# Own panels spread evenly over the first twelve units, second unit behind the first two chunks, buffers released by halves

## What was changed

- The 20 own chunks stand behind the first twelve units as 2, 2, 2, 2, 2, 2, 2, 2, 1, 1, 0, 2 (before: 6 behind unit 0, one behind units 1 to 8, two behind 9 to 11).
- Up to unit 12 TensorE signals `half_done` when the first half of a split buffer has had its last use; ScalarE then fills that half and waits for `chunk_done` only for the second.
- ScalarE copies unit 0 out of PSUM unnormalized (`first_out`), so unit 1 takes the banks without the norm; VectorE multiplies the copy by the norm in place later.
- `square_sums` moves from in front of unit 1 to between its halves, and both halves now come before `turn_unit(0)` and the gate matmuls.
- In unit 0, x is waited for tile by tile, with the gate rank's matmuls between the tiles; an extra Copy runs first on ScalarE; square additions and `lo` alternate on VectorE; `query_out` of the first panel moves to unit 2; `lo(UP_C + 1)` moves whole behind the residual and norm work of the first feed-forward panels.

```diff
-_rest = [(g, kc) for g in range(1, 5) for kc in range(4)]
-AFTER = [[_rest.pop(0) for _ in range(2 if u == 0 or u > 8 else 1)] for u in range(UNIT0)]
+_rest = [(g, kc) for g in range(5) for kc in range(4)]
+AFTER = [[_rest.pop(0) for _ in range(n)] for n in (2, 2, 2, 2, 2, 2, 2, 2, 1, 1, 0, 2)]
...
+BY_HALF = UNIT_C[12]
...
@@ panel
+                if j == KC // 2 - 1 and c < BY_HALF:
+                    ins.then_inc(half_done, 1)
@@ unit_half
-            if u:
+            if u == 1:
+                pe.wait_ge(first_out, x + 1)
+            elif u:
                 pe.wait_ge(unit_read, 2 * u - 1 + x)
...
+                if x == 1 and k == KT // 2 - 1 and c < BY_HALF:
+                    ins.then_inc(half_done, 1)
@@ tensor, the first chunks
-            pe.wait_ge(xl_done, b)
             for k in range(a, b):
+                pe.wait_ge(xl_done, k + 1)
                 first_unit(k)
+                if k >= KC:
+                    gate_rank(k, k + 1)
...
-            elif b > KC:
-                gate_rank(a, b)
-        for kc in range(4):
-            own(0, kc)
...
-        square_sums()
         after(0)
         unit_half(1, 0)
+        square_sums()
+        unit_half(1, 1)
         pe.wait_ge(ms_done, 3)
         pe.wait_ge(consts_in, 16 * NCONST)
         turn_unit(0)
         gate(0)
         gate(1)
-        unit_half(1, 1)
+        after(1)
         gate(2)
         gate(3)
-        after(1)
         unit_half(2, 0)
@@ scalar, hi
-            if before is not None:
+            by_half = before is not None and before < BY_HALF
+            if by_half:
+                act.wait_ge(half_done, before + 1)
+            elif before is not None:
                 act.wait_ge(chunk_done, before + 1)
...
+                if by_half and n.start:
+                    act.wait_ge(chunk_done, before + 1)
                 act.activation(WH[part][:, n], RAW[slot][:, n], ACT.Copy).then_inc(hi_done, 2 // len(pieces(c)))
@@ scalar, start
+        own.mark(act.activation(SM[:, 38:39], GA[:, 0:1], ACT.Copy))
...
-        hi(1)
         squares(0)
         squares(1)
+        hi(1)
         squares(2)
+        squares(3)
         hi(2)
-        squares(3)
+        for x, t in enumerate(HALVES):
+            act.wait_ge(chunk_done, 1)
+            act.activation(KVF[0][:, t], UU[x][:, 0:t.stop - t.start], ACT.Copy).then_inc(first_out, 1)
         hi(3)
-        hi(4)
-        hi(5)
-        hi(6)
...
-        hi(7)
@@ vector
+        add_squares(1)
         lo(1)
-        add_squares(1)
         add_squares(2)
         lo(2)
         add_squares(3)
         lo(3)
-        lo(4)
...
-        lo(5)
-        lo(6)
...
-            unit_out(0, x)
-            if x == 0:
-                lo(7)
+            dve.wait_ge(first_out, x + 1)
+            dve.wait_ge(rn_done, 2 + x)
+            dve.tensor_tensor(KVF[0][:, t], KVF[0][:, t], RN[:, t], ALU.mult).then_inc(unit_read, 1)
...
-        query_out(QA[:, :], 0)
...
+            if u == 2:
+                query_out(QA[:, :], 0)
...
-        lo(UP_C + 1, first_panels)
+        residual(0)
+        residual(1)
+        ffn_in(0)
+        residual(2)
+        ffn_in_low(0)
+        ffn_in(1)
+        lo(UP_C + 1)
```

More of the change, by code:

```diff
@@ L68 @@
 EARLY_N = [sum(len(EARLY.get(i, ())) for i in range(h + 1)) for h in range(HEADS)]
-_rest = [(g, kc) for g in range(1, 5) for kc in range(4)]
-AFTER = [[_rest.pop(0) for _ in range(2 if u == 0 or u > 8 else 1)] for u in range(UNIT0)]
+_rest = [(g, kc) for g in range(5) for kc in range(4)]
+AFTER = [[_rest.pop(0) for _ in range(n)] for n in (2, 2, 2, 2, 2, 2, 2, 2, 1, 1, 0, 2)]
 ORDER = []
 for _u in range(UNITS):
-    ORDER += [("unit", _u, 0)] + ([("own", 0, kc) for kc in range(4)] if _u == 0 else [])
-    ORDER += [("own", g, kc) for g, kc in (AFTER[_u] if _u < UNIT0 else [])]
+    ORDER += [("unit", _u, 0)] + [("own", g, kc) for g, kc in (AFTER[_u] if _u < UNIT0 else [])]
     if _u >= UNIT0 and _u % 2 == 0:
@@ L372, in build @@
     x_free, hi_done, lo_done, chunk_done, half_a = sem("x_free"), sem("hi_done"), sem("lo_done"), sem("chunk_done"), sem("half_a")
+    half_done, first_out = sem("half_done"), sem("first_out")
     za_high, ws_high, ws_mask, ws_done, za_ones = [sem(n) for n in ("za_high", "ws_high", "ws_mask", "ws_done", "za_ones")]
@@ L662, in first_unit @@
                     ins.then_inc(half_a if x == 0 else chunk_done, 1)
+            if k == KT // 2 - 1:
+                ins.then_inc(half_done, 1)
         def gate_rank(a, b):
@@ L671, in gate_rank @@
                     ins = pe.matmul(MB[x][0:6 * RANK, 0:n], w, XL[:, k, t], start=False, stop=k == KT - 1)
-            ins.then_inc(za_done, 1)
+            if b % KC == 0:
+                ins.then_inc(za_done, 1)
         def square_sums():
```

## What the kernel has to compute

```python
def hybrid_layer(x, ...):
    xn = rms_norm(x, g_attn_norm)
    proj = xn @ w_in
    qa, ka, va, ga, za, qb, kb, vb = jnp.split(proj, ...)
    log_a = jax.nn.log_sigmoid((za @ w_gate_up + b_gate)) / GLA_TAU
    o_a, s_a = gla_recurrence(qa, ka, va, log_a, gla_s0)
    ...
    h = x + jnp.concatenate([o_a, o_b], axis=-1) @ w_out
    f, conv_new = conv_ffn(rms_norm(h, g_ffn_norm), conv_s0, w_up, w_conv, b_conv, w_down)
    return h + f, s_a, k_buf, v_buf, conv_new
```

## Baseline

| | |
|---|---|
| time, median of 3 runs | 950.21 us (950.05 to 955.82) |
| profiled execution, its own time | 948.4 us |
| span of its slowest core (cores 942.0 to 946.6) | 946.6 us |
| PE busy | 911.9 us (96%) |
| DVE busy | 600.6 us (63%) |
| ACT busy | 547.0 us (58%) |
| DMA, mean rate | 254 GB/s |

### Profiler output for the unedited kernel

The page is one execution under the profiler, slowest core; times in us unless marked ns, Lnnn a source line. Parts: engine busy times, 40 slices in busy tenths (PEclk is TensorE's granted clock), DMA queues, the critical chain, the costliest instruction groups (busy, mean ns, idle before and its releaser), DMA issues.

```text
span 946.6 us, 13602 instructions; the slowest of 8 cores (942.0 to 946.6 us)
## 1 busy us (share of the span) xinstructions
PE 911.9 (96%) x5533; PEld 690.0 (73%) x5533; DVE 600.6 (63%) x624; ACT 547.0 (58%) x692; POOL 86.9 (9%) x132
## 2 busy tenths in 40 slices
PE   4899999999999999999999999999999999999996
PEld 4678988998889988888879756666666666656553
DVE  5885653443342333435252479999898898887886
ACT  5747643433232333424242479998888888777775
POOL 0000000000101110100100002220101001011111
PEclk9999999999999999999999999999999999999999
DMA  9699957388975255365476897999999999999992
GB/s 277 226 261 248 271 168 237 115 258 225 227 203 166 93 219 201 118 224 176 141 229 207 266 336 238 340 343 345 335 341 340 345 337 341 340 344 333 344 341 77
DMA packets 34227, 240.90 MB, mean 254 GB/s; under 512 B 5048, under 2 KB 5208, under 8 KB 8232
## 3 DMA queue, kind: packets, MB, share of 16 engines
q1 hardware_dynamic: 30692, 227.81, 74.8%
q0 software_dynamic: 3472, 12.21, 4.4%
HBM read 237.63 MB, written 19.12 MB: 271 GB/s over the span
## 4 chain that ended last, share of the span: by engine, by line
PE 77%; DMA 13%; DVE 6%; ACT 2%; issue 1%; SPq 1%; ACTq 0%; DVEq 0%
DMA w_raw<-in_w_up 7%; PE unit_b L508 5%; PE unit_a L508 5%; PE unit_b L509 5%; PE unit_b L510 5%; PE unit_a L509 5%; PE unit_a L510 5%; DMA w_raw<-in_w_down 4%; PE unit_a L487 3%; PE unit_a L488 3%; PE unit_a L489 3%; PE unit_b L487 3%; PE unit_b L488 3%; PE unit_b L489 3%; DVE w_low L1322 2%; DMA w_raw<-in_w_own 2%
## 5 line engine op out<-in xcount | busy, mean ns | idle before, releaser
L1322 DVE TENSOR_TENSOR w_low<-w_raw,w_high 128x1024 fp32r<-128x1024 f32 (+1 forms) x270 | 447.5, 1694 | 74.5 <-ACT w_high L976 74.4
L976 ACT ACTIVATE w_high<-w_raw 128x1024 fp32r<-128x1024 f32 (+1 forms) x270 | 377.4, 1434 | 192.8 <-PE unit_b L510 127.7
L508 PE MATMUL unit_a<-x_parts,w_high 128*128 128x260 f32 x400 | 114.7, 287 | 1.6 <-DVE w_low L1322 1.6
L508 PE MATMUL unit_b<-x_parts,w_high 128*128 128x258 f32 x400 | 115.3, 288 | 0.0
L509 PE MATMUL unit_a<-x_parts,w_high 128*128 128x260 f32 x400 | 113.6, 284 | 0.0
L509 PE MATMUL unit_b<-x_parts,w_high 128*128 128x258 f32 x400 | 113.6, 284 | 0.0
L510 PE MATMUL unit_a<-x_parts,w_low 128*128 128x260 f32 x400 | 113.0, 282 | 0.0
L510 PE MATMUL unit_b<-x_parts,w_low 128*128 128x258 f32 x400 | 112.3, 281 | 0.0
L1341 DVE TENSOR_TENSOR unit<-unit_b,inv_rms 128x258 f32<-128x258 f32 x27 | 11.5, 427 | 156.2 <-PE unit_b L510 156.1
L508 PEld LDWEIGHTS unit_a<-x_parts,w_high 128*128 128x128 f32 x400 | 75.6, 189 | 6.4 <-issue 5.1
L508 PEld LDWEIGHTS unit_b<-x_parts,w_high 128*128 128x128 f32 x400 | 75.2, 188 | 1.8 <-issue 1.6
(11 more groups left out here) (356 smaller groups left out, 1436.7 us busy)
## 6 DMA issues: line engine op xcount, KB each, us to landing
w_raw<-in_w_up SPq DMA_DIRECT2D x88, 1024.0 KB, 20.2
w_raw<-in_w_down SPq DMA_DIRECT2D x44, 1024.0 KB, 31.8
w_raw<-in_w_units SPq DMA_DIRECT2D x27, 1024.0 KB, 7.5
w_raw<-in_w_own SPq DMA_DIRECT2D x20, 1024.0 KB, 7.4
w_raw<-in_w_out SPq DMA_DIRECT2D x12, 1024.0 KB, 5.6
out_k_moved<-in_cache_k SPq DMA_DIRECT2D x14, 584.0 KB, 10.3
out_v_moved<-in_cache_v SPq DMA_DIRECT2D x14, 584.0 KB, 13.6
w_raw<-in_w_out_late SPq DMA_DIRECT2D x4, 1024.0 KB, 5.7
```

Source lines behind the costliest of these rows:

```text
L508: pe.matmul(out, WH[s][:, w], XH[:, k, t], start=k == 0, stop=False)
L976: act.activation(WH[part][:, n], RAW[slot][:, n], ACT.Copy).then_inc(hi_done, 2 // len(pieces(c)))
L1322: dve.tensor_tensor(WL[part][:, n], RAW[slot][:, n], WH[part][:, n].bitcast(F32), ALU.subtract).then_inc(lo_done, 2 // len(pieces(c)))
```

## A guess before measuring

It took PE, waiting up to about 75 us for weights split by ScalarE and VectorE, as the bound. Gaps of 8.3 us instead of 4.5, less some 0.5 us, gave 950.2 + 3.3 = 953.5 us, range 945.5 to 957.

## Timing with the edit

Slower: a run takes 2.0% more time than it did.

| kernel | time, median | ratio to the kernel before (95% interval) |
|---|---|---|
| changed, first measurement (4 executions) | 970.16 us (969.24 to 971.65) against 950.13 | 1.0205 (1.0175 to 1.0235) |
| changed, measured again on another chip | 952.05 us against 949.92 | 1.0016 (1.0005 to 1.0028) |
| changed, measured again on one more chip | 956.64 us against 954.82 | 1.0023 (1.0011 to 1.0035) |

In each of the four executions of the first row two to six of the eight cores had a mean granted TensorE clock of about 0.96 (full speed is 1.00), in the profiled one because they ran for 160 to 180 us at 0.81. The same came to some executions of the kernel before. The times are medians of all executions; the ratios of the second and third row leave out those in which a core had a mean clock under 0.97, which is why they are not exactly the quotients of the times.

The account below looks back on a forecast made before the run.

Parts of the forecast that it names:

- the sum: Whole kernel: 3.8 us lost in PE gaps, some 0.5 us back at the feed-forward start, 950.2 + 3.3 = 953.5 us.
- the matrix work is the same in total: Whole kernel: the change leaves PE's total matrix work the same; nothing counted for ScalarE's early Copy or unit 0's finer waits.
- The gaps of the new order: PE waits: second own chunk 0.9 us, second unit 1.8, first gate matmul 3.3, two own chunks behind it 0.6 and 1.7.
- The sum of the gaps: PE up to about 75 us: 8.3 us of gaps instead of 4.5, so 3.8 us lost.
- The four gaps that the forecast started from: PE timeline before the change, up to about 75 us: 1.24, 1.51, 0.85 and 0.92 us, 4.5 us together.
- The forecast's fifth new gap: PE in front of the second late own chunk behind the gate: a wait of 1.7 us.
- The start of the feed-forward stage: Start of the feed-forward stage, freed by the change: some 0.5 us back, by estimate.
- That gains and losses up to 75 us reach the end nearly whole: Everything after about 75 us hangs on PE, so time won or lost before then reaches the kernel's end nearly whole.

## Review

### Why the prediction was wrong

It said 953.5 us, 945.5 to 957; the measurement was 970.16 us. **The main cause of those 970.16 us is a lowered TensorE clock on two to six cores in each of its four executions: a mean of about 0.96, in the profiled one from 160 to 180 us at 0.81.** There the four cores that were hit end at 965.8 to 969.8 us, the four others at 947.9 to 949.5 us. In the later runs it does not go with the change. The same kernel, measured again beside the kernel before, took 952.05 against 949.92 us on one chip and 956.64 against 954.82 us on another; a core with a mean clock under 0.97 came to 4 of 25 of its executions, and to 9 of 59 of the kernel before on three chips. What lowers the clock, and why all four executions of the first measurement met it while three of four of the kernel before there took 949.5 to 950.2 us, stays open. That the two together, this kernel on the chip of that measurement, are more prone to it is not excluded: which chip that was is not known.

The step that failed is the sum. It was made of idle gaps, with "the matrix work is the same in total", that is, with PE at one clock throughout: a lower clock was put at nothing without a reason. The runs showed in its place 17 to 21 us lost on the cores that ran at 0.81, by the place of their first feed-forward product (572.9 to 576.4 us against 554.9 to 556.2 us on the other four).

For what the change itself does, 3.3 us more were forecast and about 1.5 us on one chip and 2.2 us on the other came, by the ratios. The direction was right. The size was not, as the points below show: errors of both signs partly cancel, so that 952.05 and 956.64 us lie in the stated range is in part luck.

- The gaps of the new order. Forecast were 0.9, 1.8, 3.3 and 0.6 us; core 2 of the first profile has 1.11, 1.59, 3.31 and 0.54 us. VectorE's alternating square additions and low parts (2.3 us each) set the first two, and the gate operands, made behind the norm with no half unit to cover them, set the third. The second and third hold on all eight cores (1.40 to 1.60 and 3.28 to 3.32 us). The first and fourth hang on the core: 0 to 1.5 us and 0 to 0.55 us.
- The sum of the gaps. Forecast were 8.3 us instead of 4.5. Added up over all waits of PE from its first product to 85 us, the cores of the kernel before idle 3.3 to 6.1 us (mean 4.6), those of the changed kernel in its second measurement 5.1 to 7.1 us (mean 6.4): 1.8 us more and not 3.8. The four gaps that the forecast started from are those of one core, and the third of them stands behind the six own chunks, not among them. The forecast's fifth new gap, 1.7 us in front of the second own chunk behind the gate, came on no core of the changed kernel's profiles (no wait there over 0.3 us).
- A missing term, the half clock. Behind the 3.31 us gap the granted clock falls to 0.50 (1.2 GHz), and the own chunk that follows takes 4.0 to 5.2 us on the cores of the changed kernel's profiles instead of 2.74 us. On all eight cores of the first profile the window from 60 to 66 us reads 0.50 to 0.72. With the gap filled it reads 1.00 on all of them, unit 2 starts 4.3 us earlier on core 4 (65.36 us against 69.70), and the kernel takes 0.9982 of the time before instead of 1.0016. The Trainium skill ("TensorE: Matmul & The Clock Gate", Part 1) says that TensorE's default is the lower of its two clocks and that activity releases it; the trace agrees in that the clock is low behind the wait and rises with the products going on, which start 0.43 us apart in the own panel at 0.50 and 0.23 us at 1.00.
- The half clock is neither all loss nor all new. It hides the forecast fifth gap: on core 2 of the first profile the chunk that starts at 61.06 us would end at 63.80 us at full clock, while VectorE begins the next chunk's low part at 63.92 us and needs about 1.2 us for its first half. By this estimate PE would have waited some 1.3 us there; in its place the chunk takes 4.41 us, 1.7 us more than 2.74. And in the profile of the kernel before three of the eight cores (0, 2 and 6, with waits of 1.9 to 2.3 us in front of unit 1) read 0.72 to 0.87 in the same window.

The rows for both: VectorE on core 2 of the first changed profile, and the window of 60 to 66 us on core 2 of the kernel before (0.72 is the clock).

```profile
63.92 4.62 DVE L1340 TENSOR_TENSOR w_low<-w_raw,w_high 128x1024 fp32r<-128x1024 f32 x4
```

```profile
60.00:66.00 6.00, 6.00 (x39) 6.00 (x38) 5.57 (x10) 2.56 (x4) 0.00 (x0) 0.72 1.21 271
```

- The start of the feed-forward stage. Forecast was 0.5 us back; between the first score product and the first feed-forward product the cores of the kernel before need 273.1 us each and those of the changed one, measured again, 271.9 to 272.1, so 1.1 us comes back. VectorE no longer splits half a chunk ahead of the first residual.

The timeline of PE of the kernel before, core 4, has there:

```profile
552.69 0.47 PE L542 MATMUL turn<-constants,residual 70*128 70x70 f32 x4 [1.11 <-DVE residual L1604]
...
554.65 0.45 PE L487 MATMUL unit_a<-w_high,ffn_in_high 128*70 128x512 f32 x1 [0.55 <-DVE ffn_in_low L1614]
```

and that of the changed kernel, measured again, core 4, no longer has the 1.11 us in front of the first product; a wait of 0.36 us stands behind it:

```profile
556.17 0.45 PE L492 MATMUL unit_a<-w_high,ffn_in_high 128*70 128x512 f32 x1 [0.56 <-DVE ffn_in_low L1629]
...
559.76 0.47 PE L553 MATMUL misc<-constants,residual 70*128 70x70 f32 x4 [0.36 <-DVE residual L1619]
```

- That gains and losses up to 75 us reach the end nearly whole. The first feed-forward product stands at 552.9 to 556.1 us on the cores of the kernel before and at 555.2 to 556.5 us on those of the changed kernel in its second measurement, 1.6 us later in the mean, and the time there is 1.5 us longer by the ratio. With the gap in front of the gate filled it stands 2.0 us earlier than before the change, and the time is 1.7 us shorter. The step holds at this size.
- The other parts. With the split buffers released whole the changed kernel took 951.36 us (1.0013), and the kernel before with only its last fourteen own chunks spread as in the change 950.41 us (0.9992): neither the release by halves nor the spread moves the time by itself. With the gap in front of the gate filled the changed kernel took 948.38 us (0.9982) on the same chip: what the change loses it loses at the gate.

### What to carry to other kernels

When work that covered a wait is moved away, look what the next engine did under it: here half a unit covered the making of the gate operands, and without it PE stood for 3.31 us and then needed 1.3 to 2.5 us more for the next chunk, at half clock. Read the granted clock of each core before any other row: a PE at 100% busy says nothing of its speed, and the cores of the first changed execution that differed by 20 us at the same work differed there. A result that comes from the clock of some cores is measured again beside the old kernel before the change is blamed for it.

### What the runs showed of the hardware

- A granted clock of 0.81, neither half nor full, held pairs of cores: 2 and 3 from 181 to about 360 us, 6 and 7 from 73 to 233 us, in one execution, while cores 0, 1, 4 and 5 read 1.00 over these stretches with the same work. Products of a unit then started 0.13 us apart instead of 0.12. The Trainium skill ("TensorE: Matmul & The Clock Gate", the section "Seeing it yourself") describes a peak-current limiter that takes a whole die to 13/16 of the clock once a third core of the die runs dense products, and holds it while the load lasts. The level agrees (13/16 is 0.81). The scope doesn't in this execution: two of the four cores of a die were held, and they were released while the same kind of products went on. In an execution of the kernel before that took 1050.13 us all four cores of one die had a mean clock of 0.82. What trips it no run here shows.
- With the same kernel, one chip was slower than the others without any such stretch: executions of the kernel before with every core at a mean clock of 0.97 or more took 952.2 to 956.2 us on one chip, 948.3 to 952.8 us on the two others.
